# Hybrid decoder layer on eight cores: the first chunk's values and logits summed by pairs of modulation panels

### What does this kernel compute?

```python
mod = (silu(c) @ w_ada + b_ada)[:, None, :]
sh1, sc1, g1, sh2, sc2, g2 = jnp.split(mod, 6, axis=-1)
h = rmsnorm(x, norm1_g) * (1 + sc1) + sh1
q, k, v, fg, xin, bg, cg = jnp.split(h @ w_in, IN_SPLITS, axis=-1)
q = rmsnorm(q per head, q_norm_g); k = rmsnorm(k per head, k_norm_g)
logf = log_sigmoid(fg + b_forget)
attn = softmax(q.k / 8 + F[t] - F[s], causal) @ v          # F = cumsum(logf)
conv = bg * causal_dwconv(cg * xin, conv_mix_w)
x = x + g1 * (concat(attn, conv) @ w_out)
h2 = rmsnorm(x, norm2_g) * (1 + sc2) + sh2
u = causal_dwconv(h2 @ w_up, ffn_conv_w)
y = (silu(u_gate) * u_val) @ w_down
x = x + g2 * y
```

### What was edited?

- Panels are loaded in pairs of a scale panel and its shift panel (4 and 0, 5 and 1, ...). w_v is the third transfer, behind the first pair. After each scale panel the two columns of `A1` that it gives are made.
- Tiles 0 to 3 of x are all issued at the start, tiles 2 and 3 into two slots of the later `X5` set, which are not in use yet. Tile 4 waits for the last panel.
- The transposed tiles 0 to 3 are copied out of PSUM unchanged (`cp`). When a pair's columns are known, two slices of `HT` of 512 columns each are multiplied and shifted in place (`mo`), the even one by VectorE and the odd one by ScalarE; then PE adds these two slices' share to the four value results and the logits' result (`v0`, `f0`: ten products a pair), which stay open in five PSUM banks over all four pairs.
- The units `v` 0 to 3 and `fg` 0 leave the first chunk's list, so `qk` 4 is its first group; transposes of tiles 4 to 7 move to positions 6, 9, 11, 14 of the list.
- The ones beside the values and the one-hot rows of `KPAD` are written by GpSimd, behind w_v; those of `QPAD` by VectorE ahead of everything. The two late panels wait for them.

The diff, without the new semaphore names and with less context:

```diff
--- before.py
+++ after.py
@@ -97,7 +97,8 @@
-    main = [group(("v", 4 * tc + t4)) for t4 in range(4)] + [group(("fg", tc))]
+    main = [group(("v", 4 * tc + t4)) for t4 in range(4)] + [group(("fg", tc))] if tc else [[]] * 5
     main += [group(("qk", tc, 4))]
@@ -136,7 +137,7 @@
         if tc < 3:
-            for k, n in enumerate((3, 7, 10, 14)):
+            for k, n in enumerate((3, 7, 10, 14) if tc else (6, 9, 11, 14)):
                 t = 4 * (tc + 1) + k
@@ -195,13 +196,24 @@
     for i in range(8):
-        put(9.0 + 4.1 * i, ("me", i), ("mm", i))
+        at = 9.0 + 4.1 * i + (7.0 if i > 1 else 0.0)
+        put(at, ("me", i), ("mm", i))
+        if i % 2:
+            put(max(at, 24.0) + 0.6, ("mo", i // 2))
+            for t in range(4):
+                put(max(at, 30.0) + 1.5, ("v0", t, i // 2))
+            put(max(at, 30.0) + 1.5, ("f0", i // 2))
     for t in range(4):
-        put((7.0, 9.0, 17.0, 21.0)[t], ("ns", t))
-        put((9.0, 11.0, 19.0, 23.0)[t], ("xn", t))
-        put((13.5, 17.5, 25.5, 29.5)[t], ("nb", t))
-        put(40.0 + t // 2, ("ea" if t % 2 else "ev", t))
-    now = 45.0
+        put(8.0 + 2.0 * t, ("ns", t))
+        put(11.0 + 2.0 * t, ("xn", t))
+        put(13.0 + 2.0 * t, ("nb", t))
+        put(14.0 + 2.0 * t, ("cp", t))
+        put(49.5, ("vc", t))
+    now = 50.0
+    put(now, ("fe", 0))
+    put(now + 1.8, ("f1", 0))
+    put(now + 4.5, ("f2", 0))
+    put(now + 7.0, ("f3", 0))
     for u in tensor_order():
@@ -276,7 +288,7 @@
-    return 8 * (t // 2 + 1) if t < 4 else 16 + 8 * (t - 3)
+    return 4 + 8 * (t - 3)
@@ -346,16 +358,20 @@
     if _u[0] == "me":
-        _take(_u, _one(4, 5, 6, 7), [("v_me", _k)])
+        _take(_u, _one(2, 3), [("v_me", _k)])
     elif _u[0] == "nb":
         if _u[1] < 4:
-            _take(_u, _one(0, 1, 2, 3), [("a_ev", 4 * (_u[1] + 1))] if _u[1] % 2 else [("v_ev", n_ev(_u[1]))])
+            _take(_u, _one(0, 1), [("v_cp", _k)])
         else:
             _take(_u, _one(6, 7) if _phase == 3 else _misc, [("v_ev", n_ev(_u[1]))])
+    elif _u[0] == "v0" and _u[2] == 0:
+        _take(("v", _u[1]), _one(4, 5, 6, 7), [("v_v", _u[1] + 1)])
+    elif _u == ("f0", 0):
+        _take(("fg", 0), _one(0, 1), [("a_e", 1)])
     elif _u[0] == "v":
-        _take(_u, _misc, [("v_v", _k)])
+        _take(_u, _misc, [("v_v", _k + 4)])
     elif _u[0] == "fg":
-        _take(_u, _misc, [("a_e", _k)])
+        _take(_u, _misc, [("a_e", _k + 1)])
     elif _u[0] == "qk":
@@ -499,7 +515,7 @@
         FCW3 = pk["fcw"].rearrange("p (n k) -> p n k", k=3)
-        PANELS = [4, 5, 6, 7, 0, 1, 2, 3] + list(range(8, 24))
+        PANELS = [4, 0, 5, 1, 6, 2, 7, 3] + list(range(8, 24))
@@ -507,7 +523,7 @@
-            return X[t % 2] if t < 16 else X5[t % 4]
+            return X5[t % 4] if t in (2, 3) or t >= 16 else X[t % 2]
@@ -520,13 +536,7 @@
                     if u[0] == "v":
-                        if u[1] == 0:
-                            pe.wait_ge(s["d_wv"], 16)
                         pe.wait_ge(s["v_ev"], n_ev(u[1]))
-                        if u[1] in (1, 2, 3):
-                            pe.wait_ge(s["a_ev"], 8 * ((u[1] + 1) // 2))
-                    elif u[0] == "fg" and tc == 0:
-                        pe.wait_ge(s["p_wfg"], 1)
                     elif u[0] == "qk" and tc == 0 and u[2] == 4:
@@ -579,6 +589,26 @@
                     ins.then_inc(s["pe_tr"], 1)
+                elif u[0] in ("v0", "f0"):
+                    i = u[-1]
+                    key = ("v", u[1]) if u[0] == "v0" else ("fg", 0)
+                    if i == 0:
+                        freed(key)
+                    if u == ("v0", 0, 0):
+                        pe.wait_ge(s["d_wv"], 16)
+                    if u == ("f0", 0):
+                        pe.wait_ge(s["p_wfg"], 1)
+                    pe.wait_ge(s["v_ev"], i + 1)
+                    pe.wait_ge(s["a_ev"], i + 1)
+                    for kc in (2 * i, 2 * i + 1):
+                        if u[0] == "v0":
+                            lhs, rhs = HT[0][:, kc, u[1] * 128:(u[1] + 1) * 128], WV[:, kc, 0:512]
+                        else:
+                            lhs, rhs = WFG[:, kc, :], HT[0][:, kc, :]
+                        ins = pe.matmul(bank(BANK[key]), lhs, rhs, start=kc == 0, stop=kc == 7)
+                    if i == 3:
+                        ins.then_inc(s["pe_v" if u[0] == "v0" else "pe_fg"], 1)
                 elif u[0] == "h":
@@ -610,7 +640,8 @@
                     if u[1] == 0:
-                        pe.wait_ge(s["v_oh"], 17)
+                        pe.wait_ge(s["v_oh"], 8)
+                        pe.wait_ge(s["p_oh"], 9)
                     if h == 0 and kind == "m":
@@ -684,7 +715,10 @@
                     if t < 16:
-                        act.wait_ge(s["d_x%d" % (t % 2)], 16 * (t // 2 + 1))
+                        if t in (2, 3):
+                            act.wait_ge(s["d_x%d" % t], 16)
+                        else:
+                            act.wait_ge(s["d_x%d" % (t % 2)], 16 * (t // 2 + (0 if t >= 4 else 1)))
                     elif t < 24:
@@ -701,15 +735,14 @@
                     act.activation(out=RSTD[:, t:t + 1], in_=RSTD[:, t:t + 1], func=AF.Exp, scale=-0.5).then_inc(s["a_rstd"], 1)
-                elif u[0] == "ea":
-                    t = u[1]
-                    act.wait_ge(s["pe_tr"], t + 1)
-                    act.wait_ge(s["v_me"], 8)
-                    act.wait_ge(s["v_a1"], 1)
-                    P = bank(BANK["nb", t]).bitcast(BF16)
-                    for c in range(8):
-                        act.activation(out=HT[0][:, c, t * 128:(t + 1) * 128], in_=P[:, c * 128:(c + 1) * 128], func=AF.Identity,
-                                       scale=A1[:, c:c + 1], bias=MODFM[:, c:c + 1]).then_inc(s["a_ev"], 1)
+                elif u[0] == "mo":
+                    c = 2 * u[1] + 1
+                    act.wait_ge(s["v_cp"], 4)
+                    act.wait_ge(s["v_me"], 2 * u[1] + 2)
+                    act.wait_ge(s["v_a1"], u[1] + 1)
+                    act.activation(out=HT[0][:, c, :], in_=HT[0][:, c, :], func=AF.Identity, scale=A1[:, c:c + 1],
+                                   bias=MODFM[:, c:c + 1]).then_inc(s["a_ev"], 1)
                 elif u[0] == "fe":
@@ -810,24 +843,34 @@
                 rows, z = halves(h)
-                dve.tensor_copy(out=KPAD[z:z + 32, h, :], in_=pk["oh"][z:z + 32, h:h + 1].to_broadcast([32, 2048])).then_inc(s["v_oh"], 1)
                 dve.tensor_copy(out=QPAD[z + 32:z + 64, h, :],
                                 in_=pk["oh"][z + 32:z + 64, h:h + 1].to_broadcast([32, 512])).then_inc(s["v_oh"], 1)
+            for h in range(8):
+                constant_rows(h)
             for u in SEQ:
                 if u[0] == "mm":
                     i = u[1]
                     pn = PANELS[i]
-                    if i == 0:
-                        dve.memset(VONES, 1.0).then_inc(s["v_oh"], 1)
-                    constant_rows(i)
                     dve.wait_ge(s["pe_me"], i + 1)
                     dve.tensor_tensor(out=MODFM[:, 2 * pn:2 * pn + 2], in0=bank(BANK["me", i])[:, 0:2],
                                       in1=pk["b_fm"][:, 2 * pn:2 * pn + 2], op=ALU.add).then_inc(s["v_me"], 1)
-                    if i == 3:
-                        dve.wait_ge(s["v_me"], 4)
-                        dve.scalar_tensor_tensor(out=A1, in0=MODFM[:, 8:16], scalar=1.0, in1=pk["g1n"], op0=ALU.add,
-                                                 op1=ALU.mult).then_inc(s["v_a1"], 1)
+                    if i % 2 == 0:
+                        dve.wait_ge(s["v_me"], i + 1)
+                        dve.scalar_tensor_tensor(out=A1[:, i:i + 2], in0=MODFM[:, 8 + i:10 + i], scalar=1.0,
+                                                 in1=pk["g1n"][:, i:i + 2], op0=ALU.add, op1=ALU.mult).then_inc(s["v_a1"], 1)
+                elif u[0] == "cp":
+                    t = u[1]
+                    dve.wait_ge(s["pe_tr"], t + 1)
+                    dve.tensor_copy(out=HT[0][:, :, t * 128:(t + 1) * 128],
+                                    in_=bank(BANK["nb", t]).bitcast(BF16).rearrange("p (a b) -> p a b", b=128)).then_inc(s["v_cp"], 1)
+                elif u[0] == "mo":
+                    c = 2 * u[1]
+                    dve.wait_ge(s["v_cp"], 4)
+                    dve.wait_ge(s["v_me"], c + 2)
+                    dve.wait_ge(s["v_a1"], u[1] + 1)
+                    dve.tensor_scalar(out=HT[0][:, c, :], in0=HT[0][:, c, :], scalar1=A1[:, c:c + 1], scalar2=MODFM[:, c:c + 1],
+                                      op0=ALU.mult, op1=ALU.add).then_inc(s["v_ev"], 1)
                 elif u[0] == "xn":
@@ -844,9 +887,6 @@
                     P = bank(BANK["nb", t]).bitcast(BF16)
-                    if t == 0:
-                        dve.wait_ge(s["v_me"], 8)
-                        dve.wait_ge(s["v_a1"], 1)
                     if t < 16 and t4 == 0 and tc >= 2:
@@ -1045,8 +1085,9 @@
```

(21 more changed lines are left out.)

2 lines of the change are left out of this document (removed), and 2 rows, old and new, of the table SEMS.

### What did one profiled run look like?

One profiled execution on the slowest core, in us unless ns is written; L12 is line 12 of the kernel. 1 busy time (PEld: TensorE's weight loads), 2 busy tenths in 40 slices (PEclk: granted clock), 3 DMA queues, 4 the chain that ended last, 5 costly groups with the idle time before them and its releaser, 6 DMA issues.

```text
span 971.6 us, 15201 instructions; the slowest of 8 cores (967.8 to 971.6 us)
## 1 busy us (share of the span) xinstructions
PE 870.9 (90%) x4640; PEld 409.9 (42%) x4640; DVE 578.8 (60%) x886; ACT 464.2 (48%) x686; POOL 182.2 (19%) x218
## 2 busy tenths in 40 slices
PE   1279779798978997989999999999999999999998
PEld 1134334344434443444444444444444444444443
DVE  4547666654554445355357888883855778778422
ACT  2334565577757776778733445452203444434000
POOL 3001133014103621000002233320001332331000
PEclk9999999999999999999999999999999999999999
DMA  9997253352102211733449776752524444341232
GB/s 174 181 202 160 47 113 72 64 98 44 28 18 55 66 44 54 207 110 131 139 133 227 133 128 114 126 89 81 199 101 112 71 68 85 65 68 20 81 136 87
DMA packets 29310, 100.38 MB, mean 103 GB/s; under 512 B 3248, under 2 KB 4528, under 8 KB 28848
## 3 DMA queue, kind: packets, MB, share of 16 engines
q0 software_dynamic: 13968, 47.73, 29.5%
q1 hardware_dynamic: 15264, 51.67, 16.2%
HBM read 129.29 MB, written 16.78 MB: 150 GB/s over the span
## 4 chain that ended last, share of the span: by engine, by line
PE 66%; DVE 11%; issue 8%; DMA 6%; ACT 6%; POOL 1%; DVEq 0%; ACTq 0%; POOLq 0%; SPq 0%
PE ps L657 23%; PE ps L556 17%; PE ps L674 15%; PE ps L623 5%; PE ps L640 5%; DMA arena<-w_v 4%; DVE arena L1004 3%; DVE arena L1007 2%; DVE arena L861 1%; DMA arena<-x 1%; ACT arena L765 1%; DVE arena L903 1%; ACT arena L698 1%; PE ps L580 1%; ACT arena L741 1%
## 5 line engine op out<-in xcount | busy, mean ns | idle before, releaser
L657 PE MATMUL ps<-arena 128*128 128x512 bf16 x1408 | 305.8, 379 | 2.5 <-DVE arena L1007 2.5
L556 PE MATMUL ps<-arena 128*128 128x512 bf16 x1056 | 268.5, 390 | 31.7 <-DVE arena L903 14.5
L657 PEld LDWEIGHTS ps<-arena 128*128 128x128 bf16 x1408 | 137.4, 98 | 169.2 <-issue 4.6
L556 PEld LDWEIGHTS ps<-arena 128*128 128x128 bf16 x1056 | 100.7, 100 | 156.1 <-issue 56.3
L765 ACT ACTIVATE arena<-ps 128x1024 bf16<-128x1024 f32 (+2 forms) x160 | 140.6, 894 | 53.8 <-PE ps L627 33.2
L674 PE MATMUL ps<-arena 128*128 128x512 bf16 x704 | 153.6, 379 | 0.8 <-DVE arena L1007 0.8
L1004 DVE SCALAR_TENSOR_TENSOR arena<-ps,arena 128x1023 f32<-128x1023 f32 x88 | 112.5, 1279 | 61.7 <-POOL arena L1117 32.9
L794 ACT ACTIVATE arena<-ps,arena 128x1024 f32<-128x1024 f32 x88 | 96.0, 1107 | 53.5 <-PE ps L657 53.5
L1007 DVE SCALAR_TENSOR_TENSOR arena<-ps,arena 128x1022 f32<-128x1022 f32 x88 | 112.7, 1281 | 9.2
L674 PEld LDWEIGHTS ps<-arena 128*128 128x128 bf16 x704 | 68.5, 98 | 82.2 <-issue 1.3
L623 PE MATMUL ps<-arena 128*128 128x512 bf16 (+1 forms) x320 | 89.0, 349 | 9.1 <-ACT arena L765 7.9
(11 more groups left out here) (88 smaller groups left out, 658.7 us busy)
## 6 DMA issues: line engine op xcount, KB each, us to landing
arena<-w_up POOLq DMA_DIRECT2D x44, 512.0 KB, 5.5
arena<-x SPq DMA_DIRECT2D x32, 512.0 KB, 4.8
arena<-w_ada POOLq DMA_DIRECT2D x24, 512.0 KB, 6.9
arena<-x1d SPq DMA_DIRECT2D x24, 512.0 KB, 4.3
x1d<-arena SPq DMA_DIRECT2D x16, 512.0 KB, 3.1
...
```

The costliest lines, as they stand in the source:

```text
L556: ins = pe.matmul(bank(BANK[u]), lhs, rhs, start=kc == 0, stop=kc == 7)
L657: ins = pe.matmul(P[:, t2 * 512:(t2 + 1) * 512], UPAN[idx % 3][:, kc, gv * 128:(gv + 1) * 128], H2T[kc][:, hf * 1024 + t2 * 512:hf * 1024 ...
```

### How long did it take before?

| | |
|---|---|
| median of 3 runs | 976.12 us (975.4 to 976.26) |
| the profiled execution, its own time | 973.3 us |
| its span, slowest core (core 1) | 971.6 us |
| spans of the eight cores | 967.8 to 971.6 us |
| PE busy | 870.9 us (90%) |
| VectorE busy | 578.8 us (60%) |
| ScalarE busy | 464.2 us (48%) |
| GpSimd busy | 182.2 us (19%) |
| HBM read / written | 129.29 MB / 16.78 MB |

### What happened to the run time?

Change in run time: -0.45%.

The median of 6 runs is **972.52 us** (970.48 to 972.73), against 976.19 (975.4 to 976.73, 6 runs) for the kernel before: a ratio of 0.9955, 95% interval 0.9942 to 0.9969, so some 4.4 us faster (3.7 by the two medians). Predicted was 970.0, and 6.1 us faster. The result lies inside the stated range, 966.5 to 974.5, but above the forecast's own band, 968.8 to 971.8. The profiled execution took 970.48, its span is 968.9 on core 2.

A forecast was written before the change was run, and what follows sets the result against it. The prediction took the order in which bytes arrive to bound the start; the earlier start and convolution summed to 6.1 us, so 973.3 - 6.1 = 967.2, plus 2.8 gives 970.0 us, range 966.5 to 974.5.

The forecast's parts named there:

- What bounds the start: Up to 61 us: full DMA engines, so the order in which bytes arrive bounds it; w_v lands at 46.6.
- where the wait goes: After the last panel: tile 4 lands at 58.1 again, keys' first square at 60.0; next wait is tile 5, 64.8.
- The sum for copy 0: First convolution copy on ScalarE: tile 5's 64.9 plus 5.8 us of work gives 70.7, 5.9 us earlier.
- The cover: Before tile 4's landing at 58.1: new work ends with 1.5 to 5 us to spare, ScalarE free at 56.5 at worst.
- the low bound: Last pair's ten products on PE: 2.8 us at the mean price, against 4.5 at the slow one.
- rival B: At the start: slow products and cast-held modulations free ScalarE at 60.7, not 58.1; 2.6 us lost, 972.6; chance 0.14.
- The copies: Transposed tiles 0 to 3 out of PSUM: 1.1 to 2.1 us each, all four done at 36 to 37.
- Rival D: GpSimd's casts at 2.5 ns an element run until 81, holding VectorE: slower, 980, 986 at worst; chance 0.05.
- What follows is released by this chain: Behind the convolution: its chain of copies and products releases the rest, so every later stage comes 6 us earlier.
- A: At the start: last panel and tiles 4 and 5 land 1.5 us earlier; gain 8.2 us, 967.9; chance 0.2.
- C: At the start: tiles 4 and 5 land 4 to 5 us later; under 2 us gain, 974.3 to 976.1; chance 0.06.
- Own time and median: Whole kernel: profiled execution 973.3 - 6.1 = 967.2; the runs' median 2.8 above it, 970.0.

The follow-up runs named there:

- e6: Changed kernel with ten more products of 512 columns, result thrown away, ahead of the last panel's own products; ratio to the kernel before 0.9964.
- e3: Changed kernel with the ones and the eight 32x2048 one-hot casts back on VectorE instead of GpSimd; 970.4 us, ratio to the kernel before 0.9956.
- e1: Changed kernel with the PSUM banks of the kernel before, from the first chunk's second convolution group on; 968.6 us, ratio to the kernel before 0.9933.
- e2: Changed kernel with the eight products of value group 4 made twice, filling PE's 2.5 us wait; 968.83 us, ratio to the kernel before 0.9936.

### Why was the prediction right and where it was wrong?

- **What bounds the start, and where the wait goes: right.** The keys' square came at 59.37 (predicted 60.0), its sum at 60.20 (60.7), tile 5 at 63.96 (64.8), copy 0 at 69.37 (70.7), z 1 at 78.73 (80.2), z 3 at 90.43 (92.3). About 0.9 us of this lead is SP's issue of tile 4 at 45.74 instead of 46.6. The sum for copy 0 has a slip that did no harm: to 64.9 it adds the 5.8 us of work that leave the stretch, where what stays is 11.5 - 5.8 = 5.7. By medians the first exponential is 7.0 us earlier, where the sum said 6.1.
- **The cover: mis-sized.** 1.5 to 5 us were given, 0.71 was measured (0.46 to 1.35 on the eight cores). The logits ended at 56.92, not 53 to 54.5, and 0.4 us past the 56.5 that was called the worst. The last ten products were as cheap as the low bound (2.3 us), but PE came late: the third pair's products ran from 47.35 at the half-clock price, 3.40 for nine records, and the last panel's small ones stood behind them until 51.6. They had waited for a modulation of 1.91 us, held by a cast. That is rival B's mechanism, in small. e6, with logits that end at 59.4, lost nothing at copy 0, since tile 5 was next late; B's 60.7 would have been past that cover, and no run shows it.
- **The copies** took 0.68 each, under the bounds of 1.1 to 2.1, and all were done by 34.8 (36 to 37 predicted): eight sliced evictions were a poor row for one wide copy.
- **GpSimd.** Eight casts took 2.08 us each with their gaps, as taken from the copy, and ended at 46.7 (50). Rival D, 2.5 ns an element, fell. The hold on VectorE was as the Trainium skill has it ("SBUF — State Buffer", section "🔬 SBUF: two separate sides"), and with it the trace agrees: a norm's scaling of 0.75 us took 3.10 from 27.38 on, beside GpSimd's memset of 3.51 us from 26.42, and the modulation at 44.92 ended at 46.83, where the last cast ended at 46.68. e3 prices it at nothing, as the sum did.
- **The step that failed is the last one**, "What follows is released by this chain" with "every later stage 6 us earlier". It took the shift at the end of the convolution, unchanged, to the end of the kernel. Of 7.0 us at the first exponential 4.0 were there at chunk 1 and 2.0 at the end. The prediction looked at every wait up to z 3 and at none behind it, and never speaks of the lines of the diff that change `_take`. They moved the first score product to other banks, which turned the first two of three waits, 0.87 and 1.02 us, into one of 2.49, with half the clock behind it on eight cores instead of two. e1 and e2 each win most of the loss at chunk 1 back. Of the 2.7 us behind chunk 1 some 1.4 are the low clock around 422 us, whose cause is open.
- **The rivals.** A's earlier landing was there for about 0.9 of 1.5 us and is in the 7.0. C's price, tiles later, wasn't seen. The median, 972.52, is B's 972.6 almost to the tenth, but not by B's way: ScalarE was free for tile 4 before it landed. A gain that is made at the start and lost behind it is what happened, and no rival named it.
- **Own time and median.** 970.48 against 967.2 for the profiled execution; its median lies 2.0 above it, where 2.8 was taken.

The forecast's side and range held because the start's gain was large enough to survive the loss. That is luck in part: the range was drawn from A to C, for what could go wrong at the start, and the loss that came had no place in it.
